# A hybrid decoder step: eighth expert block kept on chip, spill blocks placed ahead of it, its rows combined as a one-hot product

### Which function is being tuned?

```python
def moe_swiglu(x, w_router, wg, wu, wd):
    ...
    probs = jax.nn.softmax((xt @ w_router).astype(jnp.float32), axis=-1)
    top_p, top_i = lax.top_k(probs, TOP_K)
    top_p = top_p / jnp.sum(top_p, axis=-1, keepdims=True)
    ...
    for e in range(N_EXP):
        out = out + gates[:, e:e + 1] * swiglu(xt, wg[e], wu[e], wd[e])
...
            h = h + moe_swiglu(rmsnorm(h, prm['norm_ffn'][i]), prm['moe_router'][j],
                               prm['moe_w_gate'][j], prm['moe_w_up'][j], prm['moe_w_down'][j])
        gate = jax.nn.sigmoid(rmsnorm(h, prm['norm_ple'][i]) @ prm['w_ple_gate'][i])
        h = h + gate * (p[i] @ prm['w_ple_proj'][i])
    y = rmsnorm(h, prm['norm_final'])
```

### What was edited?

The spill loop now runs between the seventh and the eighth block, with transfers and buffers of its own. The eighth block's output rows are not stored to `slots_hbm`; they stay in `YO`. GpSimd's gathers start once the rows of the first seven blocks and of the spill blocks are stored, so they can run while the eighth block computes. Gates of tokens in the eighth block are taken out of the diagonal matrices and put into a one-hot matrix (128 rows by 520 tokens), which VectorE builds between the first blocks and TensorE transposes after the sixth. The combination has a third product for each output chunk, `YO` by that matrix. The squares of the norm are computed tile by tile of tokens beside the combination, and the separate block of squares is removed.

```diff
+        from_last, outside, beyond = [small[:, 660 + 10 * n:670 + 10 * n] for n in range(3)]
+        outer_gate = [small[:, 690 + 5 * n:695 + 5 * n] for n in range(2)]
...
+                for n in range(2):
+                    for rows, cols in ((P, slice(0, 4)), (NS, slice(4, 5))):
+                        S(dve.tensor_scalar(from_last[0:rows, 5 * n:5 * n + 5][:, cols], ps[0][0:rows, 96 + 5 * n:101 + 5 * n][:, cols],
+                                            float(FIRST_ROW[NEXP - 1]), None, ALU.subtract))
...
+        LAST = NBLK - 1
+        width = lambda j: WIDTHS[j] if j < NEXP - 1 else SPILL
+        rank_of = lambda j: NEXP - 1 if j == LAST else j
+        XIN2, XG2 = u_sb[:, 0:1024], u_sb[:, 1024:2048]
+        ONE_HOT = lambda tt: u_sb[:, 2048 + tt * P:2048 + (tt + 1) * P]
+        ONE_HOT_T, SECOND = u_sb[:, 2688:2688 + T], u_sb[:, 3208:3336]
+        SQ_TILE = lambda tt: A[:, 8576:9600] if tt % 2 else A[:, 7168:8192]
+        x2_in, xg2_tr, xg2_cp, one_hot, hot_mm, hot_cp, tile_sq, tile_read = map(signal, (
+            "x2_in", "xg2_tr", "xg2_cp", "one_hot", "hot_mm", "hot_cp", "tile_sq", "tile_read"))
...
+        comb_psum = lambda tt: ps[3] if tt == 4 else ps[tt % 2]
...
+        def spill_to_features(pe, k):
+
+            pe.wait_ge(x2_in.sem, x2_in.at(16) + 16 * k)
+            pe.wait_ge(xg_cp.sem, xg_cp.at(4 * NEXP))
+            for g, (f0, n) in enumerate(XG_GROUPS):
+                if g >= 2:
+                    pe.wait_ge(xg2_cp.sem, xg2_cp.at(g - 1) + 4 * k)
+                for f in range(n):
+                    mm = pe.transpose(xg_psum(NEXP, g)[:, f * P:(f + 1) * P], XIN2[:, (f0 + f) * P:(f0 + f + 1) * P], ident)
+                mm.then_inc(xg2_tr.sem, 1)
...
+        def copy_spill(act, k):
+
+            for g, (f0, n) in enumerate(XG_GROUPS):
+                act.wait_ge(xg2_tr.sem, xg2_tr.at(g + 1) + 4 * k)
+                act.activation(XG2[:, f0 * P:(f0 + n) * P], xg_psum(NEXP, g), ACT.Copy).then_inc(xg2_cp.sem, 1)
...
                 def weights(j, k):
-                    at = expert_of[0:1, j:j + 1] if k is None else expert_of[0:1, bass.ds(k + NEXP, 1)]
+                    at = expert_of[0:1, rank_of(j):rank_of(j) + 1] if k is None else expert_of[0:1, bass.ds(k + NEXP, 1)]
                     e = sp.value_load(at, min_val=0, max_val=NEXP - 1)
                     for n in range(PER_E):
...
-                        if n == 8:
+                        if k is not None and n == 0:
+                            sp.dma_start(XIN2, slot_rows(NEXP, k, 0, P)).then_inc(x2_in.sem, 16)
+                        if n == 8 and k is None and j != LAST:
                             sp.wait_ge(xg_tr.sem, xg_tr.at(4) + count(4, j, k))
-                            slots_in(sp, j + 1, k)
+                            slots_in(sp, j + 1)
 
                 slots_in(sp, 0)
-                for j in range(NEXP):
+                for j in range(NEXP - 1):
                     weights(j, None)
                 used = sp.value_load(expert_of[0:1, NBLK:NBLK + 1], min_val=0, max_val=MAXS)
                 with sp.Fori(0, MAXS) as k:
                     with sp.If(k < used):
-                        weights(NEXP, k)
+                        weights(NEXP - 1, k)
                     with sp.Else():
-                        sp.wait_ge(slab_used.sem, Q_MOE + PER_E * NEXP + PER_E * k)
-                        skip(sp, [(s, 16 * (PER_E // RING)) for s in slab_in] + [(x_in, 16)])
+                        sp.wait_ge(slab_used.sem, Q_MOE + PER_E * (NEXP - 1) + PER_E * k)
+                        skip(sp, [(s, 16 * (PER_E // RING)) for s in slab_in] + [(x2_in, 16)])
+                weights(LAST, None)
                 prefetch(sp, Q_PLE1, "w_ple1")
...
+                    if k is not None:
+                        spill_to_features(pe, k)
...
+                            if j == NEXP - 2:
+                                pe.wait_ge(hot_cp.sem, hot_cp.at(1))
...
-                        if m == 5:
-                            pe.wait_ge(x_in.sem, x_in.at(transfers(j + 2, k)))
-                            slots_to_features(pe, j + 1, k)
+                        if m == 5 and j < NEXP - 1 and k is None:
+                            pe.wait_ge(x_in.sem, x_in.at(transfers(j + 2, None)))
+                            slots_to_features(pe, j + 1)
...
-                for j in range(NEXP):
+                for j in range(NEXP - 1):
                     expert(j, None)
+                    if j == NEXP - 3:
+                        pe.wait_ge(one_hot.sem, one_hot.at(1))
+                        for tt in range(NT):
+                            w = tile_w(tt)
+                            mm = pe.transpose(ps[1][:, tt * P:tt * P + w], ONE_HOT(tt)[0:w, :], ident[0:w, 0:w])
+                        hot_mm.on(mm)
                 used = pe.value_load(expert_of[0:1, NBLK:NBLK + 1], min_val=0, max_val=MAXS)
                 with pe.Fori(0, MAXS) as k:
                     with pe.If(k < used):
-                        expert(NEXP, k)
+                        expert(NEXP - 1, k)
                     with pe.Else():
                         pe.drain()
-                        skip(pe, [(slab_used, PER_E), (xg_tr, 4), (yo_tr, 2)])
+                        skip(pe, [(slab_used, PER_E), (xg2_tr, 4), (yo_tr, 2)])
+                expert(LAST, None)
+                pe.wait_ge(yo_cp.sem, yo_cp.at(2) + count(2, LAST, None))
                 for tt in range(NT):
                     w = tile_w(tt)
-                    if tt == 4:
-                        pe.wait_ge(evac.sem, evac.at(1))
+                    if tt in (2, 3):
+                        pe.wait_ge(evac.sem, evac.at(tt - 1))
                     pe.wait_ge(picked[tt].sem, picked[tt].at(32))
                     for m in range(KD):
+                        dst = comb_psum(tt)[:, m * P:m * P + w]
                         for n in range(2):
-                            mm = pe.matmul(ps[tt % 4][:, m * P:m * P + w], PICKED(n, tt)[0:w, m * P:(m + 1) * P],
-                                           GATE_DIAG(n, tt)[0:w, 0:w], start=n == 0, stop=n == 1)
+                            pe.matmul(dst, PICKED(n, tt)[0:w, m * P:(m + 1) * P], GATE_DIAG(n, tt)[0:w, 0:w],
+                                      start=n == 0, stop=False)
+                        mm = pe.matmul(dst, YO[:, m * P:(m + 1) * P], ONE_HOT_T[:, tt * P:tt * P + w], start=False, stop=True)
                     comb_mm.on(mm)
...
+                    if k is not None:
+                        copy_spill(act, k)
...
-                    copy_features(act, j + 1, k)
+                    if j == LAST:
+                        return
+                    if k is None:
+                        copy_features(act, j + 1)
...
-                for j in range(NEXP):
+                for j in range(NEXP - 1):
                     expert(j, None)
+                    if j == NEXP - 3:
+                        act.wait_ge(hot_mm.sem, hot_mm.at(1))
+                        hot_cp.on(act.activation(ONE_HOT_T, ps[1][:, 0:T], ACT.Copy))
                 used = act.value_load(expert_of[0:1, NBLK:NBLK + 1], min_val=0, max_val=MAXS)
                 with act.Fori(0, MAXS) as k:
                     with act.If(k < used):
-                        expert(NEXP, k)
+                        expert(NEXP - 1, k)
                     with act.Else():
                         act.drain()
-                        skip(act, [(xg_cp, 4), (silu_done, KE), (y_out, 16)])
+                        skip(act, [(xg2_cp, 4), (silu_done, KE), (y_out, 16)])
+                expert(LAST, None)
+                for tt in range(NT):
+                    w = tile_w(tt)
+                    act.wait_ge(evac.sem, evac.at(tt + 1))
+                    if tt >= 2:
+                        act.wait_ge(tile_read.sem, tile_read.at(tt - 1))
+                    tile_sq.on(act.activation(SQ_TILE(tt)[:, 0:KD * w].rearrange("p (k t) -> p k t", k=KD),
+                                              h3[:, :, tt * P:tt * P + w], ACT.Square))
...
                 S(dve.tensor_tensor(by_e(prob), by_e(prob), row8(tot), ALU.mult))
+                S(dve.tensor_scalar(outside, from_last, 0.0, None, ALU.is_lt))
+                S(dve.tensor_scalar(beyond, from_last, float(P), None, ALU.is_ge))
+                S(dve.tensor_tensor(outside, outside, beyond, ALU.add))
                 for n, first in enumerate((first1, first2)):
                     S(dve.tensor_tensor(first, first, prob, ALU.mult))
                     S(dve.tensor_reduce(token_gate[n], by_e(first), AX.X, ALU.add))
+                    S(dve.tensor_tensor(outer_gate[n], token_gate[n], outside[:, 5 * n:5 * n + 5], ALU.mult))
+
+                def last_block_gates():
+
                     for tt in range(NT):
-                        S(dve.tensor_scalar(GATE_DIAG(n, tt), ident, token_gate[n][:, tt:tt + 1], None, ALU.mult))
+                        for n, dst in enumerate((ONE_HOT(tt), SECOND)):
```

(87 more changed lines are left out.)

### What does the profiler show before the change?

One profiled execution on the slowest core, in us unless ns is written; L12 is line 12 of the kernel. 1 busy time (PEld: TensorE's weight loads), 2 busy tenths in 40 slices (PEclk: granted clock), 3 DMA queues, 4 the chain that ended last, 5 costly groups with the idle time before them and its releaser, 6 DMA issues. The chain is left out here.

```text
span 2144.7 us, 33155 instructions
## 1 busy us (share of the span) xinstructions
PE 1926.2 (90%) x14068; PEld 1697.3 (79%) x14068; DVE 793.2 (37%) x1369; ACT 332.3 (15%) x684; POOL 292.5 (14%) x246
## 2 busy tenths in 40 slices
PE   6989898589999989998999776869999999999776
PEld 5877895478888878786888464759999999999665
DVE  5278555636555531326221865230100110111143
ACT  2463122001010000112231111021000000000011
POOL 0000223305443342200001100010000000000100
PEclk9999999799999999999999667978999999999888
DMA  8111000012222322212222100127677778888511
GB/s 327 69 59 50 20 4 27 36 62 79 82 95 79 106 69 83 82 65 94 76 72 100 45 21 33 40 107 234 220 252 255 241 243 302 308 287 295 215 62 40
DMA packets 66366, 264.57 MB, mean 123 GB/s; under 512 B 7305, under 2 KB 8457, under 8 KB 64937
## 3 DMA queue, kind: packets, MB, share of 16 engines
q1 hardware_dynamic: 59380, 237.48, 32.3%
q0 software_dynamic: 4912, 18.50, 2.3%
q10 hardware_dynamic: 1924, 6.44, 0.8%
HBM read 237.41 MB, written 24.99 MB: 122 GB/s over the span
## 5 line engine op out<-in xcount | busy, mean ns | idle before, releaser
L193 PE MATMUL ps<-normed,ring 128*128 128x260 f32 x1888 | 422.0, 385 | 0.0
L193 PEld LDWEIGHTS ps<-normed,ring 128*128 128x128 f32 x1888 | 360.6, 191 | 58.4 <-issue 2.4
L2560 PE MATMUL ps<-proj,ring 128*128 128x128 f32 (+5 forms) x2816 | 351.9, 288 | 0.6 <-ACT proj L2508 0.6
L2560 PEld LDWEIGHTS ps<-proj,ring 128*128 128x128 f32 x2816 | 350.9, 192 | 0.9 <-issue 0.8
L2570 PE MATMUL ps<-wide,ring 128*128 128x128 f32 (+5 forms) x1408 | 184.3, 290 | 0.0
L2570 PEld LDWEIGHTS ps<-wide,ring 128*128 128x128 f32 x1408 | 179.9, 194 | 0.4
L193 PE MATMUL ps<-proj,ring 128*128 128x260 f32 x576 | 134.2, 395 | 15.7 <-PEq L1043 8.4
L2652 DVE TENSOR_TENSOR wide<-temps,ps 128x128 f32<-128x128 f32 (+5 forms) x88 | 26.8, 304 | 327.8 <-PE ps L2560 327.8
L193 PEld LDWEIGHTS ps<-proj,ring 128*128 128x128 f32 x576 | 113.4, 198 | 35.3 <-issue 14.0
L1284 PE MATMUL ps<-proj,phase 128*128 128x260 f32 x440 | 98.9, 382 | 0.0
L1284 PEld LDWEIGHTS ps<-proj,phase 128*128 128x128 f32 x440 | 83.6, 190 | 12.8
(11 more groups left out here) (530 smaller groups left out, 2705.8 us busy)
## 6 DMA issues: line engine op xcount, KB each, us to landing
ring<-in_w_moe_gu SPq DMA_DIRECT2D x176, 512.0 KB, 4.5
ring<-in_w_moe_dn SPq DMA_DIRECT2D x64, 704.0 KB, 5.8
ring<-in_w_gu SPq DMA_DIRECT2D x44, 512.0 KB, 3.3
ring<-in_w_in_cd SPq DMA_DIRECT2D x25, 512.0 KB, 3.2
ring<-in_w_in_ab SPq DMA_DIRECT2D x22, 512.0 KB, 3.3
ring<-in_w_dn SPq DMA_DIRECT2D x16, 704.0 KB, 4.1
slots_hbm<-wide POOLq DMA_DIRECT2D x1, 8704.0 KB, 29.0
ring<-in_w_ple SPq DMA_DIRECT2D x8, 640.0 KB, 3.9
```

Source lines behind the costliest of these rows:

```text
L193: mm = pe.matmul(dst[0:width, a:a + HALF], slab[:, k * width:(k + 1) * width], x[:, a:a + HALF], start=first and k == 0, stop=last and k = ...
L2560: mm = pe.matmul(hid_psum(w, m, s), slot(q0 + 2 * m + s)[:, f * P:(f + 1) * P], XG(w, f), start=f == 0, stop=f == KD - 1)
```

### How long did it take before?

| what | value |
|---|---|
| median of 3 runs (lowest, highest) | 2143.28 us (2142.14, 2143.36) |
| the profiled execution's own time, its span | 2146.52 us, 2144.7 us |
| TensorE busy, share of the span | 1926.2 us, 90% |
| VectorE, ScalarE, GpSimd busy | 793.2, 332.3, 292.5 us |
| TensorE busy of the 60 us from 1880 to 1940 us, granted clock, traffic | 59.58 us, 1.00, 301 GB/s |
| TensorE busy of the 20 us from 2020 to 2040 us, granted clock, traffic | 10.97 us, 0.70, 312 GB/s |
| TensorE busy of the 20 us from 2060 to 2080 us, granted clock, traffic | 16.79 us, 0.77, 27 GB/s |

### What did the forecast say?

Where the change acts, spill loop, gather, combination and squares were taken to bound the kernel, not TensorE. Costs of 24.5 us less savings of 19.5 us gave about +5 us: 2148.5 us, range 2138 to 2157.

### What happened to the run time?

New time over old: 1.0054, so slower.

The changed kernel takes 2155.91 us (median of 4 runs, 2154.29 to 2156.7) against 2142.98 us before: a ratio of 1.0054, 95% interval 1.004 to 1.0067, or 12.9 us slower. The profiled execution took 2154.29 us, with a span of 2152.7 us. Busy times hardly moved (TensorE 1935.6 us, VectorE 804.2 us, ScalarE 331.7 us, GpSimd 293.5 us), so the time is lost in waits.

A forecast was written before the change was run, and what follows sets the result against it.

The forecast's parts named there:

- SyncE's loads wait for the loop: Before the eighth block: SyncE can't load its weights until through the spill loop, 13 us after the seventh block's last transposes.
- TensorE's stop: Before the eighth block: TensorE stands still with an empty ring until the first weight slab lands, about 20.5 us.
- reading the expert's number: SyncE, between the spill loop and the eighth block's first weight load: 1.5 us added to the wait.
- The other way that I named: Before the eighth block: loop delays loads much less than 13 us, stop only 10 us, time 2138 us; faster by over 0.2%: 0.14.
- the start at half the clock: Start of the eighth block: TensorE comes back from standing still at clock 0.50, costing 2 to 3 us.
- the one-hot transposes: TensorE's added transposes of the one-hot matrix, after the sixth block: a cost of about 1.5 us.
- the gathers only for the first slab: Before the eighth block: its first weight slab lands beside the gathers, taking 5 to 8 us.
- the end of the stage gets 16 us shorter: Eighth block's last transposes to the norm: row store, loop and gather leave the path; 46.4 us becomes some 30.5 us.
- a better clock: After the combination: a better TensorE clock, saving about 3.5 us together with the eighth block's missing transposes.
- the eighth block's missing transposes: Eighth block: no transposes of next rows there, saving about 3.5 us together with a better clock after the combination.
- all 240 instructions of the combination at the full clock: Combination with three products in place of two: 240 instructions at 0.11 us each, about 26 us.
- the loop's wait had been hidden before the change: Spill loop: its wait, hidden from the weights before, is now paid in front of the eighth block; no separate size.

### Why it became slower, and where the prediction was right and wrong

The main cause is the place of the spill loop. The change put seven empty turns between the seventh and the eighth expert block, and SyncE, which has to load the eighth block's weights, goes through them after TensorE has used its last slab: its first load came 13.2 us after the seventh block's last transposes started, the slab landed 6.7 us later, and TensorE stood still for 19.0 us where it had not stopped at all. With only this order undone (the loop put back behind the eighth block, so that the gather waits for it again), one-hot product and sums by tile kept, the kernel took 2143.07 us against 2143.73 us before on the same chip. With the loop taken out of both, the changed kernel took 2135.32 us and the kernel before 2135.22 us. So the loop costs 8.5 us behind the eighth block and 20.6 us ahead of it.

Point by point:

- That SyncE's loads wait for the loop: right. I took 13 us for the loop from the trace before and measured 13.2 us; I put TensorE's stop at 20.5 us and it was 19.0 us. The 1.5 us that I added for reading the expert's number are in no row: the first load came 13.2 us after the transposes in both kernels, with and without that read. The other way that I named, a stop of only 10 us and a time of 2138 us, did not come, and its price was too low: with a loop of one turn TensorE stopped for 8.9 us, and the kernel took 2149.28 us.
- That the start at half the clock costs 2 to 3 us and the one-hot transposes 1.5 us: about right. With the loop put back behind the eighth block this block took 59.5 us; in the changed kernel it took 63.3 us. For 0.8 of these 3.8 us TensorE waited once more for a slab. The other 3 us are the start at clock 0.50, which lasted 5.7 us. With the gathers held back until the block was done the low clock lasted 2.9 us, TensorE did not wait, and the block took 61.0 us. I had counted the gathers only for the first slab; they are behind 2.3 us of the block as well. Why the clock stayed low for longer beside them is not shown. The one-hot transposes lengthened the way from the sixth block to the seventh by 0.8 us (61.6 to 62.4 us).
- That the end of the stage gets 16 us shorter, and a better clock and the eighth block's missing transposes save 3.5 us more: these are the terms that were mis-sized. The stretch from the block to the norm fell by 11.8 us (46.4 to 34.6 us) and the missing transposes saved about 1.4 us (60.9 to 59.5 us): 13.2 us for the 19.5 us of my sum. I had taken all 240 instructions of the combination at the full clock, 26 us; it took 30.4 us. Its last tile, 8 tokens wide, has most of the difference (the timeline of the changed kernel, then its windows):

```profile
2055.95 0.38 PE L2634 MATMUL ps<-proj 8*128 8x8 f32 x2
...
2060.23 0.55 PE L2634 MATMUL ps<-proj 8*128 8x8 f32 x2
...
2064.08 0.60 PE L2636 MATMUL ps<-normed,proj 128*128 128x8 f32 x2
2064.71 0.23 DVE L2759 TENSOR_TENSOR resid<-ps,resid 128x64 f32<-128x64 f32 x1 [5.61 <-PE ps L2636]
```

```profile
2058.00:2060.00 2.00, 2.00 (x16) 1.90 (x15) 1.10 (x1) 0.38 (x1) 0.00 (x0) 1.00 0.03 8
2060.00:2062.00 2.00, 2.00 (x10) 1.93 (x10) 0.00 (x0) 0.00 (x0) 0.00 (x0) 0.58 0.00 0
2062.00:2064.00 2.00, 2.00 (x10) 1.95 (x9) 0.00 (x0) 0.00 (x0) 0.00 (x0) 0.50 0.00 0
```

The last tile took 8.8 us from its first product to the add, 3.5 us more than its 48 instructions at 0.11 us. Even at the full clock a pair of instructions took 0.28 us here, where a pair of the wider products takes 0.22 us; then the clock fell from 1.00 to 0.50, and a pair took 0.49 us. The norm then started at half the clock, as it had before (its first four matmuls took 2.07 us in both kernels), so the better clock that I counted on never came.

- The result: I forecast 2148.5 us, 5.5 us slower, and measured 12.9 us. The time lies within my range of 2138 to 2157 us, but only 1.1 us below its upper end. The costs and savings of the traces give +9.8 us from the seventh block to the norm (108.1 to 117.9 us), and 0.8 us for the one-hot transposes ahead of it. The other 2 us are not placed. The span less that stretch differs by up to 5.4 us between the seven traces (2031.2 to 2036.6 us) for nearly the same code, and the kernel before was profiled in an execution of 2146.52 us, 3.5 us above its median.
- That the loop's wait had been hidden before the change: only from the weights. It did delay the gather by 3.9 us and pushed the next weights into it, and without it the kernel before was 8.5 us faster. So part of what hiding the gather seemed to promise was the loop's. With the loop out of both kernels the change gains nothing. TensorE no longer waits 10.9 us for the gather, but from the first product to the norm it then takes 34.3 us in place of 27.6 us (three products in place of two, with the squares beside them), so the end is only 3.3 us shorter (39.4 to 36.1 us). The eighth block, with the gathers beside it, is 3.3 us longer (60.9 to 64.2 us).

### What carries over to other kernels?

A loop that does nothing still takes its turns (1.2 us each here), and the engine that prefetches did not load across it: ask what that engine would have loaded during those turns, and whether another engine stands still until it has. A transfer hidden under a stage that streams weights at some 300 GB/s was not free here: with no loop in the way the block beside the gathers took 64.2 us, against 59.5 us with the gathers behind it. Measure the stage with and without it. Whether loading the eighth block's first slabs ahead of the loop would keep both gains was not tried.

### What did the runs show of the hardware?

TensorE's clock fell to 1.2 GHz (0.50) while the engine was recorded busy for 2.00 of every 2.00 us; for the 4 us before the fall it ran products of at most 8 columns. It fell within this tile in all five kernels that have the third product; in the two that lack it, it fell after the last tile, when TensorE was idle. What in these products brought it down is not shown. The Trainium skill, on its page "TensorE: Matmul & The Clock Gate", Part 1, says that the gate follows how busy the engine has been, and names idleness as what throttles it. This trace agrees for the 19.0 us stop, after which the clock was 0.50; the fall in the last tile came without any idle time in the records.

An empty turn of the loop took 1.2 us on average: with one turn in place of seven SyncE's first load came 5.9 us after the seventh block's last transposes, with seven 13.2 us. The fixed part is then 4.7 us (5.9 less 1.2 us).

The eighth block's first slab landed in 3.4 us when the gathers were held back and in 6.7 us beside them. SyncE issues the slabs, GpSimd the gathers; from 1969 to 1972 us of the changed kernel the slabs' packets took 52% and the gathers' 50% of the transfer engines' time. The Trainium skill, page "DMA: Bandwidth & Descriptors", section "Issuing engines are not separate DMA queues", says that transfers from all issuing engines run on the same 16 transfer engines and interleave; the shares and the two landing times agree with that.
